# Both adaLN gates of a hybrid decoder layer computed as rows on TensorE in four column groups instead of as sums on VectorE

## The chip, the cores and the metric

The kernel runs on one core of one Trainium2 chip. The metric is the device time of one execution in microseconds (us); lower is better. The engines are called as in the profile: PE is TensorE's matmul side and PEld its weight loads, DVE is VectorE, ACT is ScalarE, POOL is GpSimd, SP is SyncE, which here only issues DMAs. A row of the trace gives a start time in us from the start of the span.

## What is computed

One layer for one sequence of 2048 tokens of width 1024, in float32. The conditioning vector `c` gives six vectors of 1024 numbers (the modulation), of which the third and the sixth are the gates:

```python
cond = jax.nn.silu(c)
mod = (cond @ w_ada[l] + b_ada[l])[:, None, :]          # (1, 6 * 1024)
sh1, sc1, gt1, sh2, sc2, gt2 = jnp.split(mod, 6, axis=-1)

h = rms_norm(x, g_pre_mix[l]) * (1.0 + sc1) + sh1
proj = h @ w_in[l]
...                                                     # conv group and gated linear recurrence
y = jnp.concatenate([y_conv, y_rec], axis=-1) @ w_out[l]
x = x + gt1 * rms_norm(y, g_post_mix[l])

h = rms_norm(x, g_pre_ffn[l]) * (1.0 + sc2) + sh2
y = hier_moe(h, ...)                                    # top-1 group, then top-2 experts
x = x + gt2 * rms_norm(y, g_post_ffn[l])
```

`w_ada` has 1024 rows and 6 x 1024 columns: 4 MB for each of the six vectors. `gt1` is needed when the first tile of the mixer's output is normed, `gt2` only at the end of the kernel.

## The kernel before

The program has two halves. `mixer_phase` does everything up to the second `x`, then come the routing and the experts. The mixer goes through the tokens in four blocks of 512 (`t` = 0 to 3). Each block has a projection (`project(t)`, 24 half pieces of `w_in`, each a product of high and rest parts in three matmuls) and then a list of steps, `steps(t)`. Each engine has its own handwritten list for block 0 (`FIRST`), blocks 1 and 2 (`MIDDLE`), block 3 (`FINAL`) and what remains after it (`TAIL`). An entry is a kind of work with its tile. The engines run their lists in order and wait for each other by semaphores, so the order written there is the order that runs.

The kinds that matter here, on PE: `mean` and `var` (sums over the conv channels), `A` (scores and transposed keys of a tile of 128 tokens), `B` (its state sums), `O` (its outputs), `oT` (outputs turned), `y` (half a tile of the product with `w_out`, 8 matmuls of 128x512 in float32, 16 rows of the trace since each matmul shows as two), `T` (the next block's input turned), `r` and `l` (a tile turned, and its router logits). On DVE: `scan`, `diff` and `head` (decays of a head), `centre` and `scale` (conv LayerNorm), `state`, `mask`, `ynorm`, `x1norm`, `place` (conv outputs into `yT`), `group` and `expert` (the first choice of experts). On ACT: `sq`, `exps`, `end`, `gate`, `key` (the keys copied out of PSUM), `ysum`, `x1sum`.

The modulation is made in two ways. Four of the six vectors are rows: `cond_wide` holds each column of `cond` followed by 31 zero columns, so a matmul with it as the stationary side fills one of four groups of 32 output partitions. The four groups of a bank are written by four matmuls of 128x32 stationary and 128x512 moving (`ada_row`, trace line L430, and `ada_row_part`, L440). ACT copies the bank to SBUF (`save_row`, L808), and `ada_columns` (L461) sums over the partitions with a matmul against ones, so that the vector stands in columns of 128. A piece of `w_ada` is 2 MB: either half the rows and all columns of a vector (`ada_slot`), or all rows and half the columns (`by_column`).

The two gates (vectors 2 and 5) are not rows. `ada_sums` on DVE multiplies each of eight 128x1024 slices by one column of `cond` and adds it to an accumulator: one `tensor_scalar` (L989) and seven `scalar_tensor_tensor` (L992) for a vector. Gate 2 is done in `FIRST`, in halves `("ada", 0)` and `("ada", 1)`. Gate 5 is done in `("late", 0)` near the start of `FINAL` and `("late", 1)` at its end. Then `ada_columns` sums its partitions: `("columns",)` for gate 2 in `FIRST`, `("last",)` for gate 5 in `TAIL`.

The matrices come so: POOL loads the pieces of gate 2 into the buffer `wo` and, when `ada_summed` says that both are used, loads `w_out` there. SP loads the first half of gate 5's matrix into `win` when the last projection is done, then four transfers that bring the first eight tiles of `x1` back (`load_residual`, 1 MB each), then the second half when the first one is summed.

Of the kernel before, what the change touches and what calls it, by code (L numbers as in the profile page):

```python
# [15 lines left out]
KD = D // P  # L16
# [6 lines left out]
T = 512  # L23
# [56 lines left out]
def mixer_phase(nc, ap, c):  # L80

    with ExitStack() as ctx:
# [9 lines left out]
        def overlaid(name, shape):  # L92
# [50 lines left out]
        ada_used, ada_summed, ada_cols_done, scale1_ready, mod_ready = (  # L143
            sem(n) for n in ("ada_used", "ada_summed", "ada_cols_done", "scale1_ready", "mod_ready"))
# [3 lines left out]
        ROW_ORDER = (0, 1, 2, 3, 6, 7, 8, 9)  # L148
# [48 lines left out]
        by_column = lambda p: heads_buf[:, 2 * p - 4:2 * p - 2].rearrange("p a (b n) -> p (a b) n", n=512)  # L197
# [6 lines left out]
        def load_ada(eng, p):  # L204
            m, half = p // 2, p % 2
            if m == 1:
# [31 lines left out]
        def present(kind, at, t):  # L238
# [7 lines left out]
            if kind in LAST_WORK:  # L246
                return t == NB - (kind == "late")
# [4 lines left out]
        FIRST_WORK = ("ada", "columns", "rows", "bias", "mods", "gains", "row", "bcopy")  # L252
        LAST_WORK = ("late", "last", "group", "expert")
# [31 lines left out]
        def _(sp):  # L285
# [34 lines left out]
            load_ada(sp, 10)  # L320
            for s in x1_stored:
                sp.wait_ge(s, 16 * EARLY_ROWS // 2)
            load_residual(sp, ap, c, range(EARLY_ROWS // 2))
            sp.wait_ge(ada_summed, 3)
            load_ada(sp, 11)

        @block.gpsimd
        def _(pool):
# [66 lines left out]
            pool.wait_ge(ada_summed, 2)  # L395
# [8 lines left out]
        def _(pe):  # L404
# [31 lines left out]
            def ada_row_part(out, p):  # L436

                pe.wait_ge(*ada_load(p))
                for k in range(KD):
                    last = nc.tensor.matmul(out[k % 4 * GROUP:(k % 4 + 1) * GROUP, :], cond_wide[:, k, :], by_column(p)[:, k, :],  # L440
# [8 lines left out]
            def ada_columns(m):  # L449

                if m in (2, 5):
                    pe.wait_ge(ada_summed, {2: 2, 5: 4}[m])
                elif m != 1:
                    pe.wait_ge(row_saved, {0: 2, 1: 4, 3: 6, 4: 8}[m])
                if m == 5:
                    pe.wait_ge(masked, NB * NT)
# [8 lines left out]
            def ada_half(half):  # L465
# [4 lines left out]
                ada_row(bank[0:2], 8 + half)  # L470

# [180 lines left out]
            FIRST = [("mean",), ("ada", 0), ("ada", 1), ("T", 0), ("var",), ("A", 0), ("T", 1), ("B", 0), ("O", 0), ("T", 2),  # L652
# [13 lines left out]
            TAIL = [("y", 0, 0), ("y", 0, 1), ("y", 1, 0), ("y", 1, 1), ("last",), ("r", 0), ("l", 0), ("r", 1), ("l", 1)]  # L666

            def steps(t):
                for kind, *at in FIRST if t == 0 else TAIL if t == NB else FINAL if t == NB - 1 else MIDDLE:
# [6 lines left out]
                    elif kind in FIRST_WORK:  # L676
                        {"ada": ada_half, "columns": middle_columns, "rows": gain_rows, "bias": bias_rows}[kind](*at)
# [39 lines left out]
        def _(act):  # L717
# [86 lines left out]
            def save_row(rows, p, columns, parts=(0, 1)):  # L804
                act.wait_ge(*rows_done(p))
                wait(act, ada_cols_done, columns)
                for r in parts:
                    A(c.grow[:, r * 512:(r + 1) * 512], rows[r][:], ACT.Copy).then_inc(row_saved, 1)  # L808
# [92 lines left out]
            def save_turned(t, i):  # L901
# [8 lines left out]
                     ("sq", 2), ("exps", 3), ("sq", 3), ("split", 0), ("xsum", 2), ("high", 0), ("key", 0), ("var",),  # L910
# [19 lines left out]
            TAIL = [("ysum", 0), ("x1sum", 0), ("ysum", 1), ("rin", 0), ("x1sum", 1), ("rin", 1)]  # L930

            def steps(t):
                for kind, *at in FIRST if t == 0 else TAIL if t == NB else FINAL if t == NB - 1 else MIDDLE:
# [4 lines left out]
                    elif kind in FIRST_WORK:  # L938
                        save_row(bank[0:2], 9, 3)
                    else:  # L940
# [31 lines left out]
        def _(dve):  # L972
# [5 lines left out]

            def ada_sums(m, halves=(0, 1)):

                if m in (2, 5):
                    dve.wait_ge(proj_ready, AU if m == 2 else NB * AU)
                for half in halves:
                    p = 2 * m + half
                    dve.wait_ge(*ada_load(p))
                    for k in range(4):
                        w, factor = ada_slot[slot_of(p)][:, k], cond[:, 4 * half + k:4 * half + k + 1]
                        if half == 0 and k == 0:
                            ins = V.tensor_scalar(ada_acc[m], w, factor, None, ALU.mult)  # L989
                        else:  # L990
                            mod_chain.sync()
                            ins = V.scalar_tensor_tensor(out=ada_acc[m], in0=w, scalar=factor, in1=ada_acc[m],  # L992
                                                         op0=ALU.mult, op1=ALU.add)
                        mod_chain.step(ins)
                    mod_chain.sync()
                    dve.sem_inc(ada_summed, 1)
# [188 lines left out]
            def gate_outputs(t, i):  # L1185
                dve.wait_ge(o_rstd, t * NT + i + 1)
                dve.wait_ge(g_parts, (t + 1) * 4)
                for h in range(NH):
# [7 lines left out]
                     ("head", 1), ("diff", 2), ("scan", 3), ("xnorm", 1), ("head", 2), ("diff", 3), ("ada", 0),  # L1196
                     ("raw", 0), ("head", 3), ("ada", 1), ("state", 0, 0), ("mask", 0), ("raw", 1), ("xnorm", 2),
# [18 lines left out]
            FINAL = [("scan", 0), ("diff", 0), ("late", 0), ("centre",), ("head", 0), ("scan", 1), ("diff", 1), ("scan", 2),  # L1216
# [7 lines left out]
                     ("logit", 3), ("place", 3), ("late", 1)]  # L1224
            TAIL = [("group",), ("ynorm", 0), ("x1norm", 0), ("expert",), ("ynorm", 1), ("x1norm", 1), ("last",), ("logit", 0), ("logit", 1)]

            def steps(t):
                for kind, *at in FIRST if t == 0 else TAIL if t == NB else FINAL if t == NB - 1 else MIDDLE:
# [4 lines left out]
                    elif kind in FIRST_WORK:  # L1233
                        {"ada": lambda half: ada_sums(2, (half,)), "mods": modulation, "gains": gains,
# [1041 lines left out]
```

## Time and profile before

| | us |
|---|---|
| median of 3 runs | 1662.14 |
| lowest and highest of them | 1656.52, 1665.27 |
| the profiled execution, its whole time | 1662.17 |
| its span in the trace | 1660.4 |

The profiled execution has 1.8 us outside its span and stands within 0.03 us of the median. The mixer takes the span up to 1066 us, with block 0's steps from 196 to 306 us and block 3's steps and the tail from 918 to 1066 us. The rest is routing and experts, which the change doesn't touch. How to read the rows: a timeline row is start, length, engine, line, instruction, output and inputs with their shapes, and how many in a row were merged. Square brackets give the idle time of the engine before it and who ended that. A row of the table by stretches gives the busy time and the TensorE clock that was granted: 1.00 is 2.4 GHz and 0.50 is 1.2 GHz.

### The profile page before, as it was taken

To read this page: it belongs to the slowest core of one execution; us is meant where nothing else is said; L and a number is where in the kernel's file an instruction comes from. 1 tells how busy PE (TensorE), PEld (TensorE's weight loads), DVE (VectorE), ACT (ScalarE), POOL (GpSimd) and SP (SyncE) were. 2 spreads that over 40 slices of the span, in tenths; PEclk is the share of its full clock that TensorE was granted. 3 is DMA by queue.
4 is the path that set the end of the run, shared out by engine and by line. 5 is a ranking of instruction groups with operands and counts; after the bars stand their busy time and mean duration, and the time that the engine had idled before them with its cause. 6 is when DMAs were issued, how large, how long until landed. Compare 5 with 4: busy or idle time off the path is not lost. (4 is left out here: it accounts for less than half of the span.)

```text
span 1660.4 us, 23932 instructions
## 1 busy us (share of the span) xinstructions
PE 1520.1 (92%) x7453; PEld 1106.6 (67%) x7455; DVE 1210.6 (73%) x1932; ACT 876.0 (53%) x1534; POOL 367.1 (22%) x396
## 2 busy tenths in 40 slices
PE   4899879999989999999999999658999999999974
PEld 2779754889755889666889565445676677766741
DVE  2587994597975598974698945576788878777837
ACT  3324362324574324563324533356788887878846
POOL 1000000000010000011000011123476667665640
PEclk8899979999999999999999998769999999999996
DMA  9452361332332323332321543469999998889859
GB/s 320 168 185 94 93 260 42 89 102 78 126 102 76 102 79 100 116 113 77 89 89 52 228 127 114 153 228 329 352 295 274 344 262 240 223 243 284 275 109 384
DMA packets 201445, 291.27 MB, mean 175 GB/s; under 512 B 10558, under 2 KB 158171, under 8 KB 201370
## 3 DMA queue, kind: packets, MB, share of 16 engines
q1 hardware_dynamic: 171840, 197.18, 34.8%
q0 software_dynamic: 29360, 92.99, 20.5%
q8 instruction: 46, 0.75, 0.2%
q14 instruction: 29, 0.24, 0.0%
q10 hardware_dynamic: 170, 0.10, 0.0%
HBM read 240.42 MB, written 59.26 MB: 180 GB/s over the span
## 5 line engine op out<-in xcount | busy, mean ns | idle before, releaser
L1038 DVE SCALAR_TENSOR_TENSOR cv<-late_rows,taps,cv 128x512 f32<-128x512 f32 x480 | 321.8, 746 | 0.0
L1962 DVE TENSOR_TENSOR w_rest<-wgu,w_high 128x1024 fp32r<-128x1024 f32 x192 | 233.8, 1221 | 88.9 <-ACT w_high L1885 85.5
L1885 ACT ACTIVATE w_high<-wgu 128x1024 fp32r x192 | 201.7, 1054 | 97.9 <-PE pgu L1830 75.9
L531 PE MATMUL bank<-wo,yT 128*128 128x512 f32 x512 | 226.5, 599 | 3.6 <-ACT hT L736 2.5
L488 PE MATMUL bank<-hT_high,tiles_operand 128*128 128x512 f32 x496 | 197.2, 398 | 1.1 <-DVE logits L1132 1.1
L489 PE MATMUL bank<-hT_operand,tiles_operand 128*128 128x512 f32 x496 | 196.6, 396 | 0.0
L490 PE MATMUL bank<-hT_high,win_operand 128*128 128x512 f32 x496 | 196.6, 396 | 0.0
L531 PEld LDWEIGHTS bank<-wo,yT 128*128 128x128 f32 x512 | 96.7, 192 | 119.7 <-issue 117.7
L1840 PE MATMUL py<-wd,hTe 128*128 x384 | 172.7, 592 | 1.8 <-DVE hTe L1985 0.9
L1828 PE MATMUL pgu<-w_high,x_high 128*128 128x512 f32 x384 | 156.8, 408 | 3.8 <-DVE x_rest L1977 3.8
L1016 DVE TENSOR_TENSOR win_operand<-win,tiles_operand 128x2048 fp32r<-128x2048 f32 x48 | 109.9, 2290 | 58.1 <-ACT tiles_operand L758 58.0
L1829 PE MATMUL pgu<-w_rest,x_high 128*128 128x512 f32 x384 | 151.9, 396 | 0.0
L1830 PE MATMUL pgu<-w_high,x_rest 128*128 128x512 f32 x384 | 150.8, 393 | 0.0
L499 PE MATMUL bank<-tiles_operand,hT_operand 128*128 128x256 f32 x512 | 144.7, 283 | 0.0
L497 PE MATMUL bank<-tiles_operand,hT_high 128*128 128x256 f32 x512 | 144.6, 282 | 0.0
L498 PE MATMUL bank<-win_operand,hT_high 128*128 128x256 f32 x512 | 143.8, 281 | 0.0
L1840 PEld LDWEIGHTS py<-wd,hTe 128*128 128x128 f32 x384 | 72.4, 189 | 74.9 <-issue 71.3
L1779 POOL DMA_INDIRECT y_dram<-yb,places x48 | 92.6, 1929 | 114.9 <-DMA y_dram<-yb,places 64.7
L488 PEld LDWEIGHTS bank<-hT_high,tiles_operand 128*128 128x128 f32 x496 | 93.4, 188 | 24.6 <-issue 2.2
L490 PEld LDWEIGHTS bank<-hT_high,win_operand 128*128 128x128 f32 x496 | 93.4, 188 | 22.8
L489 PEld LDWEIGHTS bank<-hT_operand,tiles_operand 128*128 128x128 f32 x496 | 93.4, 188 | 22.4
L330 POOL DMA_DIRECT2D tiles<-x_in x16 | 8.7, 550 | 421.6 <-PE bank L499 410.1
(389 smaller groups left out, 2846.7 us busy)
## 6 DMA issues: line engine op xcount, KB each, us to landing
win<-w_in_in SPq DMA_DIRECT2D x64, 512.0 KB, 5.2
wgu<-w_gate_in SPq DMA_DIRECT2D x32, 1024.0 KB
wgu<-w_up_in SPq DMA_DIRECT2D x32, 1024.0 KB
wd<-w_down_in SPq DMA_DIRECT2D x32, 1024.0 KB
win<-w_in_in SPq DMA_DIRECT2D x16, 1024.0 KB, 5.1
wo<-w_ada_in POOLq DMA_DIRECT2D x6, 2048.0 KB, 11.2
y_dram<-zeros POOLq DMA_DIRECT2D x17, 512.0 KB, 5.1
tiles<-x_in POOLq DMA_DIRECT2D x16, 512.0 KB, 6.0
```

What stands on the lines that cost most here:

```text
L488: nc.tensor.matmul(out[:], high[:, k, cols], hT_high[:, k, :], start=(k == 0), stop=False)
L489: nc.tensor.matmul(out[:], high[:, k, cols], hT_rest[:, k, :], start=False, stop=False)
L490: last = nc.tensor.matmul(out[:], rest[:, k, cols], hT_high[:, k, :], start=False, stop=(k == KD - 1))
L499: last = nc.tensor.matmul(to, hT_rest[:, k, tok], high[:, k, :], start=False, stop=(k == KD - 1))
L531: last = nc.tensor.matmul(out[:], yT[:, w % 2, k, :], wo[:, k, half * 512:(half + 1) * 512], start=(k == 0), stop=(k == KD - 1))
L1038: ins = V.scalar_tensor_tensor(out=cv[:, j], in0=u[:, j, w:w + T], scalar=tap, in1=cv[:, j], op0=ALU.mult, op1=ALU.add)
L1828: nc.tensor.matmul(pgu[s][:], x_high[:, k, :], w_high[:, k, :], start=(k == 0), stop=False)
L1829: nc.tensor.matmul(pgu[s][:], x_high[:, k, :], w_rest[:, k, :], start=False, stop=False)
L1830: last = nc.tensor.matmul(pgu[s][:], x_rest[:, k, :], w_high[:, k, :], start=False, stop=(k == KD - 1))
L1840: last = nc.tensor.matmul(py[half][:], hT[:, k, :], c.wd[:, bass.ds(slot, 1), k, half * 512:(half + 1) * 512].rearrange("p a n -> p (a n)" ...
L1885: A(w_high[:, QK * q:QK * q + QK, :], c.wgu[:, bass.ds(slot, 1), QK * q:QK * q + QK, :].rearrange("p a k n -> p (a k) n"), ACT.Copy).then_ ...
L1962: V.tensor_tensor(w_rest[:, part, :], c.wgu[:, bass.ds(slot, 1), part, :].rearrange("p a k n -> p (a k) n"), w_high[:, part, :].bitcast(F3 ...
```

## The change

Both gates are computed like the other four vectors. `ada_sums` is gone, with its 16 DVE instructions.

- Gate 2: PE does `ada_row` for pieces 4 and 5 in `FIRST`, as `("gaterow", 0)` behind `var` and `("gaterow", 1)` behind the first `A`. ACT copies the two banks behind its `var`. POOL loads `w_out` when PE has used piece 5.
- Gate 5: the matrix is loaded by halves of columns, piece 10 into `win`, piece 11 into the place of tiles 4 to 7 of `x1_early`. SP issues piece 11 as soon as piece 10 has landed, then two of the four residual loads, and the other two when PE has used piece 11. PE does the two pieces as `("late", 0)` and `("late", 1)` at the head of `TAIL`, ahead of the last four `y` halves. ACT copies each bank. As `cond_wide` has been overwritten by then, DVE writes a new one over `c.restart` at the end of `FINAL` (`spread_cond`: a memset of 128x256 and a copy of 128x8), and PE's late rows wait for it.

```diff
-        ROW_ORDER = (0, 1, 2, 3, 6, 7, 8, 9)
+        ROW_ORDER = (0, 1, 2, 3, 6, 7, 8, 9, 4, 5, 10, 11)
+        late_cond_wide = c.restart[:, 0:KD * GROUP].rearrange("p (k n) -> p k n", k=KD)
...
             load_ada(sp, 10)
+            sp.wait_ge(ada_in[6], 16)
+            load_ada(sp, 11)
             for s in x1_stored:
                 sp.wait_ge(s, 16 * EARLY_ROWS // 2)
-            load_residual(sp, ap, c, range(EARLY_ROWS // 2))
-            sp.wait_ge(ada_summed, 3)
-            load_ada(sp, 11)
+            load_residual(sp, ap, c, range(EARLY_ROWS // 4))
+            sp.wait_ge(*rows_done(11))
+            load_residual(sp, ap, c, range(EARLY_ROWS // 4, EARLY_ROWS // 2))
...
-            pool.wait_ge(ada_summed, 2)
+            pool.wait_ge(*rows_done(5))
             pool.dma_start(wo[:], ap["w_out"][0].rearrange("(k p) n -> p k n", p=P)).then_inc(wo_in, 16)
...
+            def gate_half(half):
+                if half == 0:
+                    pe.wait_ge(row_saved, 8)
+                ada_row(bank[0:2], 4 + half)
+
+            def late_half(half):
+                pe.wait_ge(*((masked, NB * NT), (o_saved, NB * NT))[half])
+                pe.wait_ge(cond_again, 1)
+                ada_row_part((pS, pO)[half], 10 + half)
...
-            TAIL = [("y", 0, 0), ("y", 0, 1), ("y", 1, 0), ("y", 1, 1), ("last",), ("r", 0), ("l", 0), ("r", 1), ("l", 1)]
+            TAIL = [("late", 0), ("late", 1), ("y", 0, 0), ("y", 0, 1), ("y", 1, 0), ("y", 1, 1), ("last",), ("r", 0), ("l", 0), ("r", 1), ("l", 1)]
...
+            def spread_cond():
+                mod_chain.link(V.memset(late_cond_wide, 0.0))
+                V.tensor_copy(late_cond_wide[:, :, 0:1], cond.unsqueeze(2)).then_inc(cond_again, 1)
```

PE in block 0's steps, before: `var` (L562), scores and keys of tile 0 (L576, L581), the turn of the next block's tile 1 (L421), then the first state sums.

```order
841 L562 MATMUL pO<-late_rows,ones 128x512 x4
842 L576 MATMUL pS<-heads_buf 128x128 x4
843 L581 MATMUL pT<-ident,heads_buf 128x128 x4
844 L421 MATMUL bank<-ident,win 128x128 x8
845 L592 MATMUL pD<-heads_buf,scr 128x128
```

The same place after (the lines are renumbered: L434 is `ada_row`).

```order
841 L574 MATMUL pO<-late_rows,ones 128x512 x4
842 L434 MATMUL bank<-wo,logits 32x512 x8
843 L588 MATMUL pS<-heads_buf 128x128 x4
844 L593 MATMUL pT<-ident,heads_buf 128x128 x4
845 L434 MATMUL bank<-wo,logits 32x512 x8
846 L425 MATMUL bank<-ident,win 128x128 x8
847 L604 MATMUL pD<-heads_buf,scr 128x128
```

Two groups of eight matmuls now stand ahead of the first state sums.

DVE at the start of block 3's steps, before: the conv's end, head 0's scan and difference, half a gate, then the centring (L1138) and head 0's decays.

```order
390 L1077 COPY halo<-late_rows 128x30 x4
391 L1088 SCALAR_TENSOR_TENSOR heads_buf<-restart,heads_buf 128x512
392 L1096 TENSOR_TENSOR tmp<-heads_buf 128x512
393 L989 TENSOR_SCALAR win<-win,cols 128x1024
394 L992 SCALAR_TENSOR_TENSOR win<-win,cols 128x1024 x3
395 L1138 SCALAR_TENSOR_TENSOR cv<-pS,cv 128x512 x4
```

And after.

```order
387 L1076 COPY halo<-late_rows 128x30 x4
388 L1087 SCALAR_TENSOR_TENSOR heads_buf<-restart,heads_buf 128x512
389 L1095 TENSOR_TENSOR tmp<-heads_buf 128x512
390 L1137 SCALAR_TENSOR_TENSOR cv<-pS,cv 128x512 x4
391 L1103 TENSOR_TENSOR heads_buf<-heads_buf,scr 128x512
```

The four instructions of the half gate are gone, and the centring follows at once.

PE at the mixer's end, before: tile 3's logits (L548), the last four `y` halves (L531), gate 5's columns (L461), the last two tiles.

```order
3533 L627 MATMUL pT<-ident,ob 128x128 x4
3534 L627 MATMUL pD<-ident,ob 128x128 x4
3535 L548 MATMUL bank<-wroute,tiles 128x36 x8
3536 L531 MATMUL bank<-wo,yT 128x512 x32
3537 L461 MATMUL pS<-ones,win 128x1 x8
3538 L541 MATMUL bank<-ident,tiles 128x128 x8
```

And after (L444 is `ada_row_part`).

```order
3536 L639 MATMUL pD<-ident,ob 128x128 x4
3537 L560 MATMUL bank<-wroute,tiles 128x36 x8
3538 L444 MATMUL pS<-win,restart 32x512 x8
3539 L444 MATMUL pO<-x_early,restart 32x512 x8
3540 L543 MATMUL bank<-wo,yT 128x512 x32
3541 L461 MATMUL pS<-ones,win 128x1 x8
```

Two groups of eight matmuls moved in ahead of the last `y` halves.

## Rows read from the trace of the kernel before

**Rows 1.** The page: busy time, share of the span and instructions of each engine.

```profile
PE 1520.1 (92%) x7453; PEld 1106.6 (67%) x7455; DVE 1210.6 (73%) x1932; ACT 876.0 (53%) x1534; POOL 367.1 (22%) x396
```

**Rows 2.** Timeline of PE in block 0's steps: start, us, engine, line, operation, count [idle before].

```profile
201.41 3.64 PE L430 MATMUL bank<-wo,logits 128*32 128x512 f32 x32
...
217.18 3.78 PE L562 MATMUL pO<-late_rows,ones 128*128 128x512 f32 x4 [3.45 <-ACT late_rows L869]
224.15 1.93 PE L576 MATMUL pS<-heads_buf 128*128 128x128 f32 x8 [3.19 <-DVE heads_buf L1110]
...
228.20 0.37 PE L592 MATMUL pD<-heads_buf,scr 64*128 64x128 f32 x1
...
231.24 2.08 PE L608 MATMUL pO<-heads_buf,scoreT 128*128 128x128 f32 x8 [1.88 <-DVE scoreT L1154]
```

**Rows 3.** Timeline of DVE in block 0's steps.

```profile
216.65 3.93 DVE L992 SCALAR_TENSOR_TENSOR tiles<-wo,cols,tiles 128x1024 f32<-128x1024 f32 x3
...
224.01 5.24 DVE L992 SCALAR_TENSOR_TENSOR tiles<-wo,cols,tiles 128x1024 f32<-128x1024 f32 x4
229.43 1.12 DVE L1167 SCALAR_TENSOR_TENSOR state<-state,decay,pD 128x128 f32<-128x128 f32 x4 [0.18 <-PE pT L594]
230.47 0.72 DVE L1154 COPY_PREDICATED scoreT<-causal,pS 128x512 f32<-128x512 int32 x1
```

**Rows 4.** By stretches of 1 us: length, PE busy, granted clock, DMA share, GB/s.

```profile
219.00:220.00 1.00, 1.00 (x3) 0.50 0.00 0
...
223.00:224.00 1.00, 0.00 (x0) 1.00 0.03 8
...
225.00:226.00 1.00, 1.00 (x7) 0.50 0.00 0
```

**Rows 5.** Timeline of PE at the start: two column pieces as rows.

```profile
29.44 3.64 PE L440 MATMUL pD<-heads_buf,logits 128*32 128x512 f32 x16 [2.09 <-DMA heads_buf<-w_ada_in]
...
35.01 1.92 PE L440 MATMUL pT<-heads_buf,logits 128*32 128x512 f32 x16 [0.84 <-DMA heads_buf<-w_ada_in]
```

**Rows 6.** Timeline of PE in block 3's steps.

```profile
938.47 13.90 PE L531 MATMUL bank<-wo,yT 128*128 128x512 f32 x32
952.20 1.05 PE L576 MATMUL pS<-heads_buf 128*128 128x128 f32 x8
...
955.11 0.37 PE L592 MATMUL pD<-heads_buf,scr 64*128 64x128 f32 x1 [1.42 <-ACT scr L887]
...
957.58 1.13 PE L608 MATMUL pO<-heads_buf,scoreT 128*128 128x128 f32 x8 [1.30 <-issue]
```

**Rows 7.** Timeline of DVE at the start of block 3's steps.

```profile
928.03 0.75 DVE L989 TENSOR_SCALAR win<-win,cols 128x1024 f32<-128x1024 f32 x1 [2.60 <-DMA win<-w_ada_in]
...
932.90 2.48 DVE L1138 SCALAR_TENSOR_TENSOR cv<-pS,cv 128x512 f32<-128x512 f32 x4 [0.15 <-DVE win L992]
```

**Rows 8.** Timeline of ACT in block 3's steps: the first key copy.

```profile
954.46 0.60 ACT L887 ACTIVATE scr<-pT 128x512 f32<-128x512 f32 x1
```

**Rows 9.** Timeline of PE at the mixer's end.

```profile
1018.56 3.47 PE L548 MATMUL bank<-wroute,tiles 128*128 128x36 f32 x16
1021.83 30.01 PE L531 MATMUL bank<-wo,yT 128*128 128x512 f32 x64
1051.68 1.84 PE L461 MATMUL pS<-ones,win 128*128 128x1 f32 x16
```

**Rows 10.** Timeline of DVE at the mixer's end.

```profile
1022.17 0.42 DVE L1150 COPY yT<-cv 128x512 f32<-128x512 f32 x1
1022.51 5.24 DVE L992 SCALAR_TENSOR_TENSOR win<-win,cols 128x1024 f32<-128x1024 f32 x4
...
1039.87 1.41 DVE L1118 SCALAR_TENSOR_TENSOR tiles<-bank,sums,grow 128x512 f32<-128x512 f32 x2 [7.04 <-ACT sums L844]
```

**Rows 11.** By stretches of 1 us at the mixer's end, columns as in rows 4.

```profile
1024.00:1025.00 1.00, 1.00 (x2) 0.50 0.13 49
...
1027.00:1028.00 1.00, 1.00 (x3) 1.00 0.00 0
```

More of the change, by code:

```diff
@@ L246, in present @@
             if kind in LAST_WORK:
-                return t == NB - (kind == "late")
+                return t == NB - (kind == "cond")
             return t < NB
@@ L251, in mixer_phase @@
         NEXT_WORK = ("T", "piece", "xsum", "raw", "high", "split", "xnorm", "input", "rest")
-        FIRST_WORK = ("ada", "columns", "rows", "bias", "mods", "gains", "row", "bcopy")
-        LAST_WORK = ("late", "last", "group", "expert")
+        FIRST_WORK = ("ada", "gaterow", "columns", "rows", "bias", "mods", "gains", "row", "bcopy")
+        LAST_WORK = ("cond", "late", "last", "group", "expert")
         def bank_of(unit, t):
@@ L676, in steps @@
                     elif kind in FIRST_WORK:
-                        {"ada": ada_half, "columns": middle_columns, "rows": gain_rows, "bias": bias_rows}[kind](*at)
+                        {"ada": ada_half, "gaterow": gate_half, "columns": middle_columns, "rows": gain_rows, "bias": bias_rows}[kind](*at)
+                    elif kind == "late":
+                        late_half(*at)
                     elif kind in LAST_WORK:
@@ L807, in save_row @@
                 for r in parts:
-                    A(c.grow[:, r * 512:(r + 1) * 512], rows[r][:], ACT.Copy).then_inc(row_saved, 1)
+                    A(ada_acc[p // 2][:, r * 512:(r + 1) * 512], rows[r][:], ACT.Copy).then_inc(row_saved, 1)
             def log_forget(t, h):
@@ L937, in steps @@
                         {"xsum": x_sums, "raw": raw_input, "high": high_input, "split": split_piece}[kind](t + 1, *at)
-                    elif kind in FIRST_WORK:
+                    elif kind == "row":
                         save_row(bank[0:2], 9, 3)
+                    elif kind == "gaterow":
+                        save_row(bank[0:2], 5, 3)
+                    elif kind == "late":
+                        save_row((pS, pO), 10 + at[0], 5, (at[0],))
                     else:
@@ L977, in norm_in @@
                 V.tensor_scalar(xt_of(t, i), xt_of(t, i), sums[:, i:i + 1], None, ALU.mult).then_inc(x_normed, 1)
[L979 to L996, printed above, removed]
             def modulate(t, i):
@@ L1223, in _ @@
                      ("osave", 3), ("logit", 2), ("x1norm", 3), ("oms", 3), ("state", 3, 1), ("gateo", 3),
-                     ("logit", 3), ("place", 3), ("late", 1)]
+                     ("logit", 3), ("place", 3), ("cond",)]
             TAIL = [("group",), ("ynorm", 0), ("x1norm", 0), ("expert",), ("ynorm", 1), ("x1norm", 1), ("last",), ("logit", 0), ("logit", 1)]
@@ L1233, in steps @@
                     elif kind in FIRST_WORK:
-                        {"ada": lambda half: ada_sums(2, (half,)), "mods": modulation, "gains": gains,
+                        {"mods": modulation, "gains": gains,
                          "bcopy": bias_to_rows}[kind](*at)
                     elif kind in LAST_WORK:
-                        {"late": lambda half: ada_sums(5, (half,)), "last": last_gain, "group": first_groups, "expert": first_experts}[kind](*at)
+                        {"cond": spread_cond, "last": last_gain, "group": first_groups, "expert": first_experts}[kind](*at)
                     else:
```

31 lines of the change are left out of this document (14 added, 17 removed).

## The prediction

> **What bounds the kernel now.** I read the page first: PE is busy for 1520.1 of 1660.4 us, DVE for 1210.6 [rows 1]. So work that leaves DVE and lands on PE helps only where PE is waiting for DVE at that place, and work that PE takes on costs its full length wherever PE has no gap. The question is then local, at three places, and I read the timelines of PE, DVE and ACT at each.
>
> Block 0's steps: PE ends `var` at 217.18 + 3.78 = 220.96, then idles 3.19 us until DVE has made head 3's decays, and starts tile 0's scores at 224.15 [rows 2]. On DVE half of gate 2 lies ahead of those decays and the other half ahead of `state` and `mask` of tile 0 [rows 3]. But the state update at 229.43 waited 0.18 us for PE's state sums, and not for the gate: the two came out nearly even.
>
> Block 3's start: PE runs without a gap through `y` until 952.20 and starts the scores at once [rows 6]. DVE's half gate delays its list by 932.90 - 928.3 = 4.6 us (`mean` ends on PE at 928.3, an estimate from the gapless chain), and the wait for its matrix, 2.60 us, is in this too [rows 7].
>
> The mixer's end: PE goes from tile 3's logits straight into 30.01 us of `y`, and only behind them come the last two tiles, whose logits end the mixer [rows 9]. DVE's second half of gate 5 starts at 1022.51 and takes 5.24 us. The expert choice behind it is over some 5 us later, and then DVE idles 7.04 us until 1039.87 [rows 10].
>
> **The change part by part.** The price of a gate row on PE comes first. Two halves of a vector, 32 rows of the trace, took 3.64 us at the full clock [rows 2], so one piece of 2 MB takes 1.82 us. The same amount by column pieces took 3.64 us at half clock and 1.92 us at full [rows 5]. So a piece costs 1.8 to 1.9 us at full clock and 3.64 us at half.
>
> *Gate 2, the DVE side.* Eight DVE instructions go, 0.75 + 3.93 + 5.24 = 9.9 us (the first is as long as the one in rows 7). Head 3's decays then come before `var` is over: they took about 2 us on DVE and were started behind 4.7 us of gate. So the idle 3.19 us ahead of the scores is gone as a wait for DVE.
>
> *Gate 2, the PE side.* Into that gap goes the first piece, and the second stands between the scores and the turn `T`. Both pieces of the matrix have landed: the DMA share at 219 us is 0.00 [rows 4]. From 224.15 to 228.20 PE did scores, keys and turn in 4.05 us, at half clock [rows 2, 4]. The same eight score instructions took 1.05 us at full clock in block 3 against 1.93 here [rows 2, 6]. I take 2.5 us for the three at full clock. The state sums, at 228.20 before, then start at
> - 220.96 + 1.82 + 2.5 + 1.82 = 227.1 with everything at full clock, 1.1 us earlier;
> - 220.96 + 3.64 + 4.05 = 228.65 with the rows at full and the rest at half clock, 0.45 us later;
> - 220.96 + 7.28 + 4.05 = 232.3 with everything at half clock, 4.1 us later.
>
> Which of them holds hangs on the granted clock. It was at half while `var` ran, rose to full while PE idled behind it, and fell to half again as the scores began, after that idle time [rows 4]. In the new order there is no idle time ahead of the scores, so I take the first: -1.1 us. The Trainium skill ("TensorE: Matmul & The Clock Gate", Part 1 on the HAM clock gate) says that the throttled clock is the default and activity releases it; by that rule the filled gap keeps the clock up, and by the rows read alone as they stand (half clock for scores, keys and turn) the sum would be 1.5 us higher.
>
> What B's start gives goes on to tile 0's outputs: `state` 1.12 and `mask` 0.72 stand between [rows 2, 3], and DVE now has nothing else ahead of them. From there DVE's and PE's lists are as before. ACT's two copies of the rows, about 1.1 us, stand behind its `var` while `T` runs on PE, and delay nothing that I can find. `w_out` is issued up to 2 us earlier, and `y` didn't wait for it.
>
> *Gate 5, the half at block 3's start.* DVE is 4.6 us ahead from 928.3 on, and ACT, which follows it, too. PE stays bound by `y` until 952.20 [rows 6]. Behind it PE waited 1.42 us for ACT's key copy, which ran at 954.46 though the keys were there at about 953.7 [rows 6, 8]. That copy can come 0.7 us earlier and the chain of tile 0 behind it as well: -0.7 us. The bounds are 0 and the two idle times together, 1.42 + 1.30 = 2.7 us.
>
> *Gate 5, the half at the mixer's end.* Removing 5.24 us of DVE there gives nothing, since DVE idles 7.04 us behind it [rows 10].
>
> *The late rows.* They stand ahead of the 30 us of `y`, on the path. First, a new wait: PE needs the new `cond` from DVE, which can be written only behind `place` at 1022.17 + 0.42 [rows 10]. The two small DVE instructions have no row of before; each lies between nothing and 0.42 us, the length of that copy of 128x512, and I take 0.5 us for both with the semaphore. So PE starts at about 1023.1 in place of 1021.83 [rows 9]: +1.3 us, with bounds 0.8 and 1.8. Queued behind this wait on PE are all of the last `y`, and ACT, DVE and POOL wait for those. Then the two pieces, 2 x 1.82 = +3.6 us if they cost what they do at full clock. At this place the clock was at half until about 1026 and full afterwards [rows 11]; before, 4.4 us of `y` ran at half. If the rise comes at the same time, the same stretch is slow and only its content changes, so the sum is 3.6. If it comes later by as long as the rows take, up to 3.6 us more are lost. ACT's copies lie under the first `y` half, the columns are the 1.84 us that stood there before [rows 9].
>
> *DMAs.* SP is moved: piece 11 is issued once piece 10 has landed. Piece 10 landed at 928.0 at the latest [rows 7], so both are in long before 1023, and nobody waits. Two residual loads are issued near 1027 in place of 920, into a buffer read at the kernel's end. Cost nothing; SP has only the barrier of the mixer behind it, 40 us later.
>
> *Sum:* -1.1 - 0.7 + 1.3 + 3.6 = +3.1 us. The profiled execution's span becomes 1660.4 + 3.1 = 1663.5, with 1.8 outside it 1665.3 us. Its own time equals the median of the runs shown, so the forecast for the median is 1665.3.
>
> **The rivals.**
>
> *The clock doesn't keep up in block 0.* The two other starts of the state sums give +0.45 or +4.1 in place of -1.1, so 1666.8 or 1670.5 us. For it: the clock changes every few us there, whatever PE does. Against it: the cause named, idle time, is gone.
>
> *Slower: the rows don't lift the clock.* They use 32 of the 128 columns of the stationary side. If PE counts as little active during them, the late rows take 7.3 us at half clock and the 4.4 us of slow `y` come on top, as before: -0.7 + 1.3 + 7.3 = 7.9, and with block 0 at half clock too +4.1, in all 12.0: 1674 us. Against it: rows of this kind started at full clock and ran at it throughout [rows 2], and the second piece in rows 5 did too. It decides from 8.3 us on, which needs both places at half clock.
>
> *Faster: DVE was what held block 0.* If the 9.9 us gone from DVE shorten block 0's steps by themselves, since its backlog there (head, state, mask, and what follows) is worked off earlier, the sum is -9.9 - 0.7 + 4.9 = -5.7: 1656.5 us. For it: DVE is busy nearly without a gap from 216 to 229. Against it: PE's only waits for DVE there are 3.19 and 1.88 us [rows 2], the first now filled with rows, the second the plain length of `state` and `mask`.
>
> **How the numbers follow.** Forecast 0.52; the clock in block 0 at half for part or all 0.22; slower by both places 0.10; DVE in block 0 0.16. The likeliest gives 1665.3. The range reaches from 1657.5, most of the third rival with the scatter, to 1672, above the first rival's worst. The runs of before scatter by 0.5% themselves (1656.52 to 1665.27), and about 0.5% or 8.3 us is what a measurement of this kernel can tell from no change. Faster by more than that needs more than the third rival's price: 0.07. Slower needs the second rival or a late rise of the clock with a bad block 0: 0.12. The rest, 0.81, is no change that can be told.
>
> **What would show it.** In the trace of after: no idle time on PE between `var` and tile 0's scores in block 0, the state sums 1 us earlier, and a clock of 1.00 under the two gate rows. In block 3, the first state sums within about 1 us of the end of the keys. At the end, an idle time of about 1 us on PE that DVE's copy to `restart` ends, then 16 + 16 rows in 3.6 us, and `y` taking 28 to 30 us. The prediction is wrong if the stretch from `var` to the first outputs in block 0 moves by more than 2 us, if the late rows take over 5 us, or if a later stage starts waiting for the residual loads.

## The result, and the profile after

The changed kernel takes 1664.11 us (median of 20 runs, 1661.96 to 1665.76), the kernel before 1660.80 us on the same chips (20 runs, 1655.88 to 1665.27). The ratio is 1.0018 with a 95% interval of 1.0010 to 1.0025, so the change costs 3 us (1.7 to 4.2). The forecast was +3.1 us, 1665.3. The interval leaves no change out, but lies under the 0.5% that the prediction called the least to tell. The two profiled executions lie closer: 1660.4 and 1661.9 us of span, +1.5. Where they differ by stage is the subject of what follows; the difference between them is smaller than that of the medians since the profiled execution of before was slower (1662.17 us) than the median of its 20 runs, and that of the changed kernel a little faster (1663.67 us) than its own.

The page of the changed kernel, against [rows 1]: PE has 6.2 us more, DVE 18.8 us less.

```profile
PE 1526.3 (92%) x7518; PEld 1105.3 (67%) x7519; DVE 1191.8 (72%) x1918; ACT 878.4 (53%) x1538; POOL 364.8 (22%) x396
```

The timeline of PE in block 0's steps, after, against [rows 2]; L434 are the two gate rows.

```profile
216.62 3.78 PE L574 MATMUL pO<-late_rows,ones 128*128 128x512 f32 x4 [2.77 <-ACT late_rows L883]
220.33 3.02 PE L434 MATMUL bank<-wo,logits 128*32 128x512 f32 x16
223.28 1.16 PE L588 MATMUL pS<-heads_buf 128*128 128x128 f32 x8
...
224.81 1.92 PE L434 MATMUL bank<-wo,logits 128*32 128x512 f32 x16
226.66 1.09 PE L425 MATMUL bank<-ident,win 128*128 128x128 f32 x8
227.68 0.37 PE L604 MATMUL pD<-heads_buf,scr 64*128 64x128 f32 x1
...
230.73 1.16 PE L620 MATMUL pO<-heads_buf,scoreT 128*128 128x128 f32 x8 [1.88 <-DVE scoreT L1153]
```

The timeline of DVE there, after, against [rows 3].

```profile
228.92 1.12 DVE L1166 SCALAR_TENSOR_TENSOR state<-state,decay,pD 128x128 f32<-128x128 f32 x4 [9.60 <-PE pT L606]
```

The same place by stretches of 1 us, after, against [rows 4]: length, busy time of PE, PEld, DVE, ACT and POOL, granted clock, DMA share, GB/s.

```profile
221.00:222.00 1.00, 1.00 (x8) 0.20 (x4) 0.00 (x0) 0.94 (x4) 0.00 (x0) 0.50 0.00 0
222.00:223.00 1.00, 1.00 (x12) 0.20 (x4) 0.00 (x0) 0.58 (x1) 0.00 (x0) 0.70 0.00 0
223.00:224.00 1.00, 1.00 (x10) 0.72 (x7) 0.00 (x0) 0.00 (x0) 0.00 (x0) 1.00 0.00 0
```

The idle time ahead of the scores is gone, and DVE, which had been nearly gapless here, waits 9.60 us for PE. But the first group of rows ran mostly at half clock (0.50, then 0.70) and took 3.02 us, the second at full clock took 1.92. From the end of `var` to the first state sums there are 7.28 us (227.68 - 220.40) against 7.24 before, and to the first outputs 10.33 against 10.28. The 1.1 us that the prediction had there didn't come.

The timeline of PE in block 3's steps, after, against [rows 6].

```profile
950.70 1.05 PE L588 MATMUL pS<-heads_buf 128*128 128x128 f32 x8
...
952.88 0.37 PE L604 MATMUL pD<-heads_buf,scr 64*128 64x128 f32 x1 [0.69 <-ACT scr L901]
...
955.34 1.13 PE L620 MATMUL pO<-heads_buf,scoreT 128*128 128x128 f32 x8 [1.30 <-issue]
```

The wait for the key copy is 0.69 us in place of 1.42. Scores to first outputs take 4.64 us against 5.38: -0.74, as the prediction has it.

The timeline of PE at the mixer's end, after, against [rows 9]; L560 are the last tile's logits ahead of `y`, L444 the two late rows.

```profile
1017.73 1.96 PE L560 MATMUL bank<-wroute,tiles 128*128 128x36 f32 x16
1020.84 3.23 PE L444 MATMUL pS<-win,restart 128*32 128x512 f32 x16 [1.15 <-issue]
1023.77 2.41 PE L444 MATMUL pO<-x_early,restart 128*32 128x512 f32 x16
1026.10 27.73 PE L543 MATMUL bank<-wo,yT 128*128 128x512 f32 x64
1053.67 1.84 PE L461 MATMUL pS<-ones,win 128*128 128x1 f32 x16
```

The timeline of DVE there, after, against [rows 10].

```profile
1019.84 0.42 DVE L1149 COPY yT<-cv 128x512 f32<-128x512 f32 x1
1020.25 0.27 DVE L1282 MEMSET restart<- 128x256 f32 x1
1020.56 0.17 DVE L1283 COPY restart<-cols 128x8 f32<-128x8 f32 x1
```

By stretches of 1 us, after, against [rows 11], same columns.

```profile
1018.00:1019.00 1.00, 1.00 (x11) 1.00 (x11) 0.00 (x0) 0.66 (x1) 0.96 (x2) 1.00 1.00 225
...
1022.00:1023.00 1.00, 1.00 (x11) 0.35 (x7) 0.93 (x3) 0.00 (x0) 0.00 (x0) 0.50 0.99 406
...
1025.00:1026.00 1.00, 1.00 (x12) 0.16 (x4) 0.47 (x2) 0.00 (x0) 0.00 (x0) 1.00 0.00 0
```

PE idles 1.15 us. The page calls it issue, but it ends at 1020.84, 0.1 us after DVE's copy to `restart` (L1283, 1020.56 + 0.17): it is the new wait. Then the rows take 5.26 us (1020.84 to 1026.10) in place of 3.6: the clock was full under the logits and the wait, fell just behind it (0.66 at 1021, 0.50 at 1022), and came back as the second group ran (0.64 at 1024). On the other side the logits take 1.96 us and not 3.47, and `y` 27.73 us and not 30.01. From the start of the logits to the end of `y` it is 36.10 us against 33.28 before: +2.8, not +4.9.

All of the 1.5 us between the two spans, cut at six instructions of PE that both kernels have:

| stretch | before | after | difference |
|---|---|---|---|
| start to the end of `var` | 220.96 | 220.40 | -0.56 |
| to block 0's first `y` | 38.01 | 36.66 | -1.35 |
| to block 3's first scores | 693.23 | 693.64 | +0.41 |
| to its first outputs | 5.38 | 4.64 | -0.74 |
| to the last logits ahead of `y` | 60.98 | 62.39 | +1.41 |
| to the gains at the experts' start | 50.26 | 53.10 | +2.84 |
| to the end | 591.58 | 591.07 | -0.51 |

The +1.41 lies where the change put no instruction on PE: after ran a half-clock stretch there (granted clock 0.79 from 961 to 965, 0.72 from 965 to 968; 1.00 before). Of the thirteen traces of this document the six with such a stretch at 955 to 967 us take 61.9 to 62.6 us here, the seven without one 60.6 to 61.0, and the kernel with the rows spread, below, is once among the six (61.9) and once among the seven (60.6): this stretch differs between executions of one program.

A second trace of the changed kernel repeats the five middle rows within 0.1 us. Its `var` ends at 219.79, and its last row is 593.8 us, 2.7 us longer than in the first, with the same instructions. So the first and the last row can differ by this much with no cause in the program, and the +1.5 us of this table is less certain than its terms between them.

### The profile page after: what moved, and what is told of

Same layout as the page of the kernel before. It is cut to its first block and busy times, and to the rows that moved or that the text cites. A ratio compares the mean times of both kernels' runs of the same rounds, so it can differ in the third digit from the quotient of the medians.

```text
span 1661.9 us, 24048 instructions
## 1 busy us (share of the span) xinstructions
PE 1526.3 (92%) x7518; PEld 1105.3 (67%) x7519; DVE 1191.8 (72%) x1918; ACT 878.4 (53%) x1538; POOL 364.8 (22%) x396
```

## The experiments

The theory: each of the three places counts by itself, gate 5's rows cost their length and the wait ahead of them, and the granted clock is a second term at each place. The rivals: that the gates have little to do with it and the clock alone moves the time, and that DVE's share sets block 0. The ratios are to the kernel before, run beside each; one thousandth is 1.66 us.

**Gate 2 alone, gate 5 alone.** The first takes of the diff only what touches block 0; the second is the changed kernel without it (gate 2 by `ada_sums` again).

```diff
-        ROW_ORDER = (0, 1, 2, 3, 6, 7, 8, 9)
+        ROW_ORDER = (0, 1, 2, 3, 6, 7, 8, 9, 4, 5)
```

> Only the gate of the mixer is made as rows on PE; the ffn gate stays as two sums on DVE, as before. Theory A, the prediction's own sum (gate rows at full clock in the gap behind var): 1.1 us faster than before. Theory B, from the trace of the changed kernel (the clock rises only in the middle of the first gate row, so the filled gap and the longer row cancel): no difference, within 0.7 us. Rival (DVE held block 0): 5 to 10 us faster. In the trace: var's end to the first state sums takes 6.1 us by A, 7.2 by B.

```diff
-        ROW_ORDER = (0, 1, 2, 3, 6, 7, 8, 9, 4, 5, 10, 11)
+        ROW_ORDER = (0, 1, 2, 3, 6, 7, 8, 9, 10, 11)
```

> Only the ffn gate is made as late rows on PE; the mixer's gate stays as sums on DVE. Theory A (every late row costs its length on the path: 1.3 of wait and 3.6 of rows, less 0.7 gained at block 3's start): 4.2 us slower than before. Theory B (the rows cost that, but the half-clock stretch at the mixer's end gets shorter, as in the trace of the changed kernel): 2 to 3 us slower. Rival (the change's cost comes from gate 2): no difference.

Gate 2 alone: 0.9993 (0.9980 to 1.0006). Gate 5 alone: 1.0021 (1.0005 to 1.0036), +3.5 us, between its two expectations. So what the change costs, +0.0018, comes from gate 5; gate 2 reads as 1.2 us faster, and its interval leaves from 3.3 us faster to 1.0 slower. In the trace of gate 2 alone the first group of rows takes 2.12 us, the state sums start 6.39 us and the outputs 9.43 us behind `var`, 0.85 us sooner than before: near theory A, not B. PE there:

```profile
221.53 2.12 PE L430 MATMUL bank<-wo,logits 128*32 128x512 f32 x16
...
227.99 0.37 PE L597 MATMUL pD<-heads_buf,scr 64*128 64x128 f32 x1
...
231.03 1.16 PE L613 MATMUL pO<-heads_buf,scoreT 128*128 128x128 f32 x8 [1.88 <-DVE scoreT L1160]
```

Gate 5 alone has the first outputs of block 3 after 4.64 us, as the changed kernel, and gate 2 alone after 5.64: the -0.74 belongs to gate 5. At the mixer's end gate 5 alone has the instructions of the changed kernel, but not its times (L563 the logits, L445 the first late rows):

```profile
1019.39 3.46 PE L563 MATMUL bank<-wroute,tiles 128*128 128x36 f32 x16
1024.01 3.64 PE L445 MATMUL pS<-win,restart 128*32 128x512 f32 x16 [1.15 <-issue]
...
1029.57 27.73 PE L546 MATMUL bank<-wo,yT 128*128 128x512 f32 x64
```

Here the clock was at half from about 1018 to 1028 us, under the logits, the wait and most of the rows, and full under all of `y`. From the start of the logits to the end of `y` it is 37.91 us, 4.6 more than before and not 2.8. The kernel without gate 2's rows, below, has the same tail and 37.60 us there.

**The late rows left out, and done twice.** In the first, the matmuls of the late rows are missing (gate 5 has a wrong value, nothing else); in the second each row is computed twice.

```diff
-                ada_row_part((pS, pO)[half], 10 + half)
+                pe.wait_ge(*ada_load(10 + half))
+                pe.sem_inc(ada_used, 4)
```

> The changed kernel without the two groups of late matmuls: the ffn gate is copied from whatever stands in the banks, so this part of the result is left out of the computation; loads, waits, copies and columns stay. Theory A: 3.6 us faster than the changed kernel, since the wait of 1.2 us for the new cond stays. Theory B (without the rows the stretch at half clock falls on the y matmuls again): 1.5 to 2.5 us faster than the changed kernel. Rival (the rows hide under something): no difference to the changed kernel.

```diff
+                for k in range(KD):
+                    nc.tensor.matmul((pS, pO)[half][k % 4 * GROUP:(k % 4 + 1) * GROUP, :], late_cond_wide[:, k, :], by_column(10 + half)[:, k, :],
+                                     start=k < 4, stop=k >= 4, skip_group_check=True)
                 ada_row_part((pS, pO)[half], 10 + half)
```

> The changed kernel with each of the two groups of late matmuls done twice (the first time for nothing, result unchanged). Theory A (rows cost their length at full clock, 1.82 a group): 3.6 us slower than the changed kernel. Theory B (rows at half clock for the most part): 5 to 7 us slower. Rival (rows lift the clock for the y behind them, so more of them cost less): 2 us or less.

Without them 0.9983 (0.9967 to 0.9999), with twice the number 1.0038 (1.0026 to 1.0050). Against the changed kernel's 1.0018 that is -5.8 us and +3.3 us. The doubling is as expected: each further group costs its full-clock length. PE at the mixer's end of the doubled kernel:

```profile
1021.15 3.62 PE L484 MATMUL pS<-win,restart 128*32 128x512 f32 x16 [1.15 <-issue]
1024.48 2.00 PE L444 MATMUL pS<-win,restart 128*32 128x512 f32 x16
1026.28 1.93 PE L484 MATMUL pO<-x_early,restart 128*32 128x512 f32 x16
1027.99 1.93 PE L444 MATMUL pO<-x_early,restart 128*32 128x512 f32 x16
```

Only the group behind the wait is slow. So the clock comes up while such rows run, and the slow stretch is paid once. In the traces the two agree: from the logits to the end of `y` it is 3.4 us more with the rows doubled (39.46) and 3.4 us less without them (32.71), where the slow stretch behind the wait falls on `y` (29.18 us and not 27.73). The -5.8 us of the timed runs has an interval of 2.7 us to either side, so it tells neither from the 3.6 us expected nor from the 3.4 of the trace. The trace without the rows also names what ends the wait: DVE's copy to `restart`.

**The new `cond` earlier.** DVE writes it behind head 3 of the last steps, where `restart` is free, and not behind `place`.

```diff
-("scale",), ("head", 3),
+("scale",), ("head", 3), ("cond",),
...
-                     ("logit", 3), ("place", 3), ("cond",)]
+                     ("logit", 3), ("place", 3)]
```

> The changed kernel with the new cond written behind head 3 of block 3, in place of the end of DVE's list, so that the late rows need not wait for it. Theory A (the wait is on the path by its own length): 1.2 us faster than the changed kernel. Rival (the wait falls into time that the clock gives back): no difference. In the trace: the 1.15 us of idle time ahead of the late rows are gone.

1.0006 (0.9994 to 1.0017), 2.0 us below the changed kernel where 1.2 were expected; intervals of 1.2 to 1.9 us to either side can't tell these two apart, so the size is read from the trace. PE at the mixer's end:

```profile
1017.65 1.97 PE L560 MATMUL bank<-wroute,tiles 128*128 128x36 f32 x16
1019.55 1.92 PE L444 MATMUL pS<-win,restart 128*32 128x512 f32 x16
1021.29 1.90 PE L444 MATMUL pO<-x_early,restart 128*32 128x512 f32 x16
1023.12 27.73 PE L543 MATMUL bank<-wo,yT 128*128 128x512 f32 x64
```

No wait, and no slow group: 3.57 us for both (1019.55 to 1023.12). The stretch is 33.20 us, 2.9 less than after: 1.15 of the wait itself, and 1.7 for the clock that fell behind it. Four traces have this wait with the clock at full ahead of it (the changed kernel twice, the rows left out, the rows doubled), and in all four the clock fell in the wait or within 0.5 us behind it. In this trace, and in the next two kernels, where `y` follows the logits without a wait, it stayed up. In the two with the clock at half already (gate 5 alone, and without gate 2's rows) no run shows what the wait costs beyond its length. So a short wait on PE can be worth more than its length. And 33.20 against 33.28 before: two groups of rows more, at no time, since before spent 3.9 us here on half clock (3.47 - 1.87 in the logits, 30.01 - 27.7 in `y`).

**The late rows behind `y`, in PE's gaps.** The rows go between the turns and logits of the last two tiles; then, also, the last residual loads behind the first experts' weights.

```diff
-            TAIL = [("late", 0), ("late", 1), ("y", 0, 0), ("y", 0, 1), ("y", 1, 0), ("y", 1, 1), ("last",), ("r", 0), ("l", 0), ("r", 1), ("l", 1)]
+            TAIL = [("y", 0, 0), ("y", 0, 1), ("y", 1, 0), ("y", 1, 1), ("r", 0), ("late", 0), ("l", 0), ("late", 1), ("r", 1), ("last",), ("l", 1)]
```

> The changed kernel with the late rows moved behind the last y: the first group behind the turn of tile 14, the second behind its logits, the columns ahead of the last logits, ACT's copies behind its rin and x1sum; the new cond is written behind head 3 in block 3. Both groups fall into idle times of PE (0.8 and 2.3 us there), so theory A expects 4.9 us less than the changed kernel (1.3 + 3.6), and up to 1 us given back at the columns, which now stand ahead of the last logits: 0.5 to 2 us faster than before. Theory B expects 2 to 3 us less than the changed kernel, level with before. Rival (the chain of tile 15 is delayed by the rows ahead of its turn, as ACT's copies stand in it too): 1 to 2 us less than the changed kernel only.

```diff
-            sp.wait_ge(*rows_done(11))
-            load_residual(sp, ap, c, range(EARLY_ROWS // 4, EARLY_ROWS // 2))
...
+        load_residual(sp, ap, c, range(EARLY_ROWS // 4, EARLY_ROWS // 2))
```

> The kernel with the late rows in the gaps of the tail, and with the two residual loads that waited for them moved behind the first experts' weights. In the trace of the kernel with the rows in the gaps, PE had finished the mixer at 1059.0 but the engines met only at 1064.5. Theory D: the last store of the normed x1 (issued at 1054.1) stood behind the 2 MB of residual loads that the late rows released at 1052.9; so without them the meeting comes 4 to 5 us earlier and the kernel is 4 to 5 us faster than that one, 5 to 6 us faster than before. Rival (the store takes 10 us by itself there): no difference to the kernel with the rows in the gaps.

The first: 0.9994 (0.9981 to 1.0007). PE ended the mixer at 1059.0, but the engines met only at 1064.5. From the timeline of all engines in the first kernel (start, us, engine, line), the loads, the last store, the last logits, and the first work of the experts:

```profile
1052.90 0.87 SPq L1647 DMA_DIRECT2D x_early<-x_dram  x2
...
1054.14 0.53 POOL L357 DMA_DIRECT2D xn_dram<-tiles  x1 [2.65 <-DVE tiles L1126]
...
1056.54 2.47 PE L560 MATMUL bank<-wroute,tiles 128*128 128x36 f32 x16
...
1064.50 0.53 POOL L1447 MEMSET expert_start<- 128x512 bf16 x1 [9.82 <-POOLq L82]
```

And its DMA issues from 1050 to 1066 us: transfer, count, KB each, us from issue to landing.

```profile
x_early<-x_dram SPq DMA_DIRECT2D x2, 1024.0 KB, 7.6
...
x_dram<-tiles POOLq DMA_DIRECT2D x1, 512.0 KB, 2.9
xn_dram<-tiles POOLq DMA_DIRECT2D x1, 512.0 KB, 8.2
```

The two residual loads wait for piece 11, which now is used late, so they go out 1.2 us ahead of POOL's last store, and that store lands after 8.2 us, while the one of the same size ahead of it took 2.9. The second kernel confirms it at the place: there both stores land after 2.9 us, the engines meet at 1061.2, and the gains start 45.56 us behind the logits in place of 50.24. But its ratio is 0.9987 (0.9975 to 0.9998), 1.2 us below the first and not the 4 to 5 expected: the stretch from the gains to the end is 594.0 us against 590.8. The trace has a wait there that none of the other twelve has, for the first gather of tokens (`xg`), 31 us behind the gains:

```profile
1094.76 1.54 PE L1821 MATMUL pt<-ident,xg 128*128 128x128 f32 x6 [2.08 <-DMA xg<-xn_dram,rows]
```

The residual loads were issued at 1080.2 us, the gathers at 1088.5 and 1090.7, and the DMA engines were busy in full up to 1093. So the loads stood in the experts' way instead: 2.1 us of the 3.2 are this wait. It is one trace, and this part scatters by as much as 2.7 us between the two traces of the changed kernel.

**The rows spread.** Late row 0 goes into PE's gap ahead of the last tile's turn, before the last `y` (its piece into `x1_early`, so that the residual loads can be issued as soon as that row is done); late row 1 into the gap behind tile 0's turn; `cond` early.

```diff
+("l", 2), ("early", 0), ("r", 3), ("oT", 2), ("oT", 3), ("l", 3)]
...
+            TAIL = [("y", 0, 0), ("y", 0, 1), ("y", 1, 0), ("y", 1, 1), ("r", 0), ("late", 1), ("l", 0), ("last",), ("r", 1), ("l", 1)]
```

> The two places swapped (piece 10 in the place of x1_early, piece 11 in win): the first late group stands ahead of the turn of tile 13 in block 3, where PE idled 1.66 us, and releases the residual loads at about 1016; the second stands behind the turn of tile 14 in the tail, its columns behind the logits of tile 14. Theory D: no transfer is in the way of the last stores, both groups and the columns lie in idle time of PE: 5 to 6 us faster than before. Rival (the first group delays tile 13's turn by its own length): 3 to 4 us faster than before.

> The kernel with one late group in block 3's gap and one in the tail's gap, beside the changed kernel on the same chip: 4 to 5 us faster than before, 7 to 8 us faster than the changed kernel.

0.9974 (0.9963 to 0.9984), and in a second set 0.9979 (0.9969 to 0.9988): 1657.12 and 1656.75 us, by the ratios 3.5 to 4.3 us below before and 6 to 7 below the changed kernel (1.0018 and 1.0017), a little less than the 5 to 6 and then 4 to 5 us expected. PE at its mixer's end, first set:

```profile
1011.53 1.92 PE L444 MATMUL pS<-x_early,restart 128*32 128x512 f32 x16
...
1018.14 27.71 PE L543 MATMUL bank<-wo,yT 128*128 128x512 f32 x64
1046.66 1.92 PE L444 MATMUL pO<-win,restart 128*32 128x512 f32 x16
...
1062.84 3.78 PE L1513 MATMUL pgain<-gain_diag,ones 128*128 128x512 f32 x4 [3.03 <-ACT gain_diag L1470]
```

Row 0 stands where PE would wait for the normed tile anyway (1.66 us before), and behind `y` row 1 stands among waits of 0.80 and 2.29 us. From the logits ahead of `y` to the gains it takes 46.40 us, 6.7 less than after and 3.9 less than before. In the second set it is 47.81, with `y` at 29.28 us and not 27.71, since the clock was at half for a stretch within it. The 3.9 us are as much as before spent on half clock at this place: the rows themselves cost nothing here, and why the clock stayed up under the logits is not shown. So gate 5 on PE need not cost; it was its place, with the wait ahead of it, that made it cost.

**Gate 2's rows left out, and the changed kernel again.** In the first the matmuls of gate 2's rows are missing. Its wrong gate changes what the experts get (their part takes 631 us in place of 591), so its time (1.0246) says nothing, and only its trace up to there is read.

```diff
-                ada_row(bank[0:2], 4 + half)
+                pe.wait_ge(*ada_load(4 + half))
+                pe.sem_inc(ada_used, 4)
```

> The changed kernel without the two groups of gate rows in block 0: the mixer's gate is copied from whatever stands in the banks, so this part of the result is left out of the computation; loads, waits and copies stay. Nothing of DVE's sums is there either. Theory A (with the sums gone PE is what holds block 0, so each row costs its 1.8 us there): 3.6 us faster than the changed kernel. Rival (the rows are hidden behind something that DVE or ACT does): no difference. This also bounds what leaving DVE's sums out can bring by itself.

> The changed kernel once more, beside the others of this call on the same chip. 3 us slower than before, by the first comparison. In the trace, var's end to the first outputs of block 0 takes 9.2 to 9.4 us, as in the seven other kernels with gate rows, if the 10.3 us of its first trace came from where the clock changed; 10.3 us again if it belongs to this kernel.

PE in block 0's steps, without the rows:

```profile
218.76 3.78 PE L575 MATMUL pO<-late_rows,ones 128*128 128x512 f32 x4 [3.45 <-ACT late_rows L884]
222.33 1.16 PE L589 MATMUL pS<-heads_buf 128*128 128x128 f32 x8
...
228.30 1.16 PE L621 MATMUL pO<-heads_buf,scoreT 128*128 128x128 f32 x8 [1.89 <-DVE scoreT L1154]
```

And the same in the changed kernel, taken a second time:

```profile
216.01 3.78 PE L574 MATMUL pO<-late_rows,ones 128*128 128x512 f32 x4 [2.87 <-ACT late_rows L883]
219.73 3.07 PE L434 MATMUL bank<-wo,logits 128*32 128x512 f32 x16
```

With neither rows nor sums, `var` to the first outputs takes 5.76 us. The sums on DVE made it 10.28 (+4.5), the rows on PE make it 9.24 to 9.43 in the seven other kernels that have them (+3.5 to +3.7), and 10.33 and 10.39 in the two traces of the changed kernel (+4.6). The 9.2 to 9.4 that I expected of the repetition did not come, and the changed kernel itself measured 1.0017 (1.0008 to 1.0027) again. In its two traces the first group runs mostly at half clock (3.02 and 3.07 us, against 1.92 to 2.12 in the others). In both, `var` also ended sooner (220.40, 219.79) than in the other eight traces with rows (220.90 to 222.86), and the clock had run otherwise well ahead of the rows: it was full from 190 to 211 us, where the other eleven traces, before among them, have it at half twice by then. So the rows did not cause this. Whether it is a property of this program or of these executions stays open: the others have the same instructions in block 0, and only what comes behind it differs.

## Why the prediction came out as it did

The total came out (+3.1 forecast, +3.0 measured, 1.7 to 4.2 by its interval), but two of its four terms did not in the changed kernel's traces; their misses went against each other, along with stretches that it had at nothing. That the two totals agree within 0.1 us is luck.

- *Gate 2, -1.1: missed in the changed kernel.* The step that failed is "I take the first": full clock from the first gate row on. The clock was at half when `var` ended, and rose only within the first group. That is the prediction's first rival, in a middle form: one group at 3.02 us, the rest at full clock, +0.04 us in place of -1.1. Its range of starts, -1.1 to +4.1, held it. In seven other kernels with these rows the term was -0.85 to -1.04, so the cost of the rows and the end of the wait for DVE were read rightly. What came back as time was later: from the first outputs to the first `y` it took 26.33 us in place of 27.73, -1.40, a term that the prediction did not have. Its size goes by the clock. In this part each trace has one to three stretches at half clock: with one it takes 25.5 to 25.6 us (five traces), with two 26.3 to 26.6 (six), with three 27.7 (before, and gate 5 alone, the two with the sums on DVE). So from `var` to the first `y` the rows on PE gained 1.3 to 3.2 us in all ten traces that have them; why the clock falls less often there is not shown.
- *Block 3's start, -0.7: right,* -0.74 in the changed kernel and 4.63 or 4.64 us from scores to outputs in every other kernel without gate 5's sums. It was read from when the key copy could start, [rows 6] and [rows 8], and not from DVE's 4.6 us.
- *The wait for the new `cond`, +1.3: its direct size right, its price not.* It took 1.15 us, and the two DVE instructions with their gap 0.48 us (1020.25 to 1020.73) against 0.5. But the clock fell behind it, which cost another 1.7 us.
- *The late rows, +3.6: mis-sized by that.* They took 5.26 us, above the 5 us that the prediction named as the sign of an error. "If the rise comes at the same time, the same stretch is slow and only its content changes" also failed: the logits ahead of the wait ran at full clock here (1.96 us against 3.47), and `y` ran at full clock throughout (27.73 against 30.01), 3.8 us back. The place cost +2.8 and not +4.9. But with gate 5 alone and without gate 2's rows that sentence held: the slow stretch began ahead of the logits, as before, only its content changed, and the place cost +4.6 and +4.3. And what the changed kernel saved here it had spent shortly before, in the half-clock stretch of the +1.41. From block 3's first outputs to the end of `y` it takes 94.3 us before, 98.5 in both traces of the changed kernel, 98.9 and 98.6 in those two: +4.2 to +4.6. So 1.3 + 3.6 was 0.3 to 0.7 too much for the whole, and where the slow stretches fall was what it could not tell.
- *The residual loads: right* in the changed kernel (issued at 1026.28, nobody waits). The same loads, issued at 1052.90 with the rows behind `y`, held up POOL's last store: what made them free was the place, not their kind.
- *The rivals.* That the clock stays down under the rows is refuted: in every trace with them it came up within them or was up, and the doubled rows took 1.93 us. The Trainium skill ("TensorE: Matmul & The Clock Gate", Part 1 on the HAM clock gate) has activity release the throttled clock, and the late rows agree, rising from 0.50 at 1022 us to 1.00 at 1025 with PE busy in full. It need not come at once: in the kernel before PE was busy in full for 9 us at 0.50, as the last section shows. That DVE held block 0 by its 9.9 us is refuted as well: DVE now idles 9.60 us, and the outputs come at most 1.0 us sooner in any kernel with the rows. It did hold it by 4.5 us, as the kernel with neither sums nor rows shows (5.76 us against 10.28), more than the 3.19 us that PE idled; the rows took 3.5 to 4.6 of them back.

## What to carry to other kernels

Work moved from a waiting partner onto the bound engine costs its whole length, unless it lands in a gap of that engine: with the same two groups of rows the kernel was 3 us slower than before when they stood behind a wait at the head of a gapless chain, and 4 us faster when they stood in two gaps with nothing to wait for. A wait that is put ahead of a long chain on PE is to be priced with the clock as well (here 1.15 us came to 2.9 in the trace and 2.0 in the timed runs), so what ends it should be made early. A stretch of the trace should be compared over several executions before it is explained: the same program put its half-clock stretches at different places, worth 1 to 2 us each. When work is moved, look at each DMA that was waiting for it, since the loads it releases may then meet a store that everybody waits for.

## What the runs showed of the hardware

Full PE activity and a half-speed clock went together for 9 us, and no run shows why. In the kernel before, by stretches of 1 us:

```profile
1017.00:1018.00 1.00, 1.00 (x6) 0.73 (x5) 0.60 (x3) 0.24 (x2) 0.10 (x1) 0.50 0.66 254
...
1019.00:1020.00 1.00, 1.00 (x7) 1.00 (x6) 0.00 (x0) 0.49 (x1) 0.80 (x2) 0.50 1.05 229
```

PE is busy 1.00 from 1017 us on, in turns, in logits of 36 columns and in `y`, at a granted clock of 0.50; the clock rose only within 1026 to 1027 (0.76). The changed kernel ran the same logits at 1.00. The same instructions, from the logits to the end of `y`, thus take 29.4 us in three traces (all at full clock) and 33.3 us in the one before. Nor had I expected that 2 MB of loads on SP's queue would make a store of 512 KB on POOL's, issued 1.2 us later, land after 8.2 us instead of 2.9, on the path that all engines wait for.
